# Mixer C's 31-tap convolution: 12 taps of two of the four tiles as multiply-adds on VectorE, and a sigmoid gate

### What does this kernel compute?

```python
def _dwconv(x, w, b, pad_left, pad_right):          # depthwise: one filter per channel
    ...
    return y + b.astype(x.dtype)

def _conformer_conv(xc, w, b, g, beta):             # D_C = 512, CONV_C_W = 31
    v = xc[..., :D_C] * jax.nn.sigmoid(xc[..., D_C:])
    half = (CONV_C_W - 1) // 2
    v = _dwconv(v, w, b, half, half).astype(jnp.float32)
    mu = jnp.mean(v, axis=-1, keepdims=True)
    var = jnp.mean(jnp.square(v - mu), axis=-1, keepdims=True)
    v = (v - mu) * lax.rsqrt(var + EPS) * g.astype(jnp.float32) + beta.astype(jnp.float32)
    return jax.nn.silu(v).astype(xc.dtype)

def _layer(...):
    h = _rmsnorm(x, norm_mix) * (1 + scale1) + shift1
    u = h @ w_in
    xa, ya, xb, xc = jnp.split(u, [D_A, 2 * D_A, 2 * D_A + D_B], axis=-1)
    ...
    out_c = _conformer_conv(xc, conv_c_w, conv_c_b, ln_c_g, ln_c_b)
    ...
```

### What does the change do?

For tiles 0 and 1 the diagonal weights hold 19 taps, for tiles 2 and 3 still 31. The other 12 taps of tiles 0 and 1 are instructions on DVE over all 1,280 tokens, which accumulate into the tile's float32 buffer (the first also adds the bias). DVE then adds PE's sum from PSUM, where ACT copied it out before. The taps are placed between the `glu` steps. The gate is `Sigmoid` where it was `Tanh` of half the argument, plus one, with a factor 0.5 later. Two small buffers move into another that is free at that time.

```diff
+TAPS = [19, 19, 31, 31]
...
             def conv_c(l, j):
                 b = ("dgC", l, j)
-                bv = wblk(b, 31)
+                bv = wblk(b, TAPS[j])
                 pe.wait_ge(*landed(b))
                 pe.wait_ge(*S["vph"].at(l, j, 1))
                 for c, (t0, W) in enumerate(CH):
                     g0, ng = CHSEG[c]
-                    bk = take("four", ("cc", l, j, c), S["vc"].at(l, j, c))
+                    bk = take("four", ("cc", l, j, c), S["vcd" if j < 2 else "vc"].at(l, j, c))
                     group(bk, W, [(bv[:, t, :], vpads[j % 2][:, g0:g0 + ng, t:t + 256])
-                                  for t in range(31)]).then_inc(*S["cc"].inc(l, j, c))
+                                  for t in range(TAPS[j])]).then_inc(*S["cc"].inc(l, j, c))
...
@@ ScalarE @@
-                act.activation(out=T1[:, t0:t0 + W], in_=ps[:, bank_of[("incv", l, j, c, 1)], 0:W], func=AF.Tanh,
-                               scale=0.5).then_inc(*S["tg"].inc(l, j, c))
+                act.activation(out=T1[:, t0:t0 + W], in_=ps[:, bank_of[("incv", l, j, c, 1)], 0:W],
+                               func=AF.Sigmoid, scale=1.0).then_inc(*S["tg"].inc(l, j, c))
...
-                act.wait_ge(*S["mA"].at(l, 7))
-                for c in range(3):
-                    conv_out(l, 0, c)
...
-                    conv_out(l, 1, c)
                     group_square(l, "A", 2 + c)
...
@@ VectorE @@
+            def glu(l, j, c):
...
+                dve.tensor_tensor(out=vpad[:, g0:g0 + ng, 15:271],
+                                  in0=T1[:, t0:t0 + W].rearrange("p (a b) -> p a b", a=ng, b=SEG),
+                                  in1=ps[:, bank_of[("incv", l, j, c, 0)], 0:W].rearrange("p (a b) -> p a b", a=ng, b=SEG),
+                                  op=ALU.mult).then_inc(*S["glu"].inc(l, j, c))
...
+            def taps(l, j, t0, t1):
+
+                v = vcs[j].rearrange("p (a b) -> p a b", a=NSEG, b=SEG)
+                dve.wait_ge(*S["vph"].at(l, j, 1))
+                for t in range(t0, t1):
+                    w = pvc("cct", l, (t - TAPS[j]) * 2 + j)
+                    if t == TAPS[j]:
+                        dve.tensor_scalar(out=v, in0=vpads[j][:, :, t:t + 256], scalar1=w, scalar2=pvc("ccb", l, j),
+                                          op0=ALU.mult, op1=ALU.add).then_inc(*S["tap"].inc(l, j, t))
+                    else:
+                        dve.wait_ge(*S["tap"].at(l, j, t - 1))
+                        dve.scalar_tensor_tensor(out=v, in0=vpads[j][:, :, t:t + 256], scalar=w, in1=v, op0=ALU.mult,
+                                                 op1=ALU.add).then_inc(*S["tap"].inc(l, j, t))
+
+            def conv_out(l, j):
+                dve.wait_ge(*S["tap"].at(l, j, 30))
+                for c, (t0, W) in enumerate(CH):
+                    dve.wait_ge(*S["cc"].at(l, j, c))
+                    dve.tensor_tensor(out=vcs[j][:, t0:t0 + W], in0=vcs[j][:, t0:t0 + W],
+                                      in1=ps[:, bank_of[("cc", l, j, c)], 0:W], op=ALU.add).then_inc(*S["vcd"].inc(l, j, c))
...
-                glu(l, 0)
-                glu(l, 1)
+                for c in range(3):
+                    glu(l, 0, c)
+                taps(l, 0, 19, 27)
+                glu(l, 1, 0)
+                glu(l, 1, 1)
+                taps(l, 0, 27, 31)
+                glu(l, 1, 2)
                 if l == 0:
                     mod_final(0, 2)
-                glu(l, 2)
+                conv_out(l, 0)
+                taps(l, 1, 19, 24)
+                glu(l, 2, 0)
+                taps(l, 1, 24, 28)
+                glu(l, 2, 1)
+                taps(l, 1, 28, 31)
+                glu(l, 2, 2)
                 recip(("B", l), None)
                 for c in range(3):
                     group_prep(("B", l), c)
+                conv_out(l, 1)
                 for i in range(4):
                     scale_group(l, "B", i)
-                glu(l, 3)
+                for c in range(3):
+                    glu(l, 3, c)
```

More of the change, by code:

```diff
@@ L30 @@
 PV_LAYER = [("nm", 16), ("nf", 16), ("caw", 32), ("cab", 8), ("ba", 16), ("bx", 16), ("lam", 16),
-            ("ccb", 4), ("lng", 4), ("lnb", 4), ("on", 16), ("bmod", 96)]
+            ("ccb", 4), ("lng", 4), ("lnb", 4), ("on", 16), ("bmod", 96), ("cct", 24)]
 PV_OFF = {}
@@ L42 @@
 HEAD = 1
-COLS = {"out1": 3072, "inB": 2048, "dgC": 31 * 128}
+TAPS = [19, 19, 31, 31]
+COLS = {"out1": 3072, "inB": 2048}
 def mods_after(l, at):
@@ L154, in ffn_of, with cols @@
     return b[1] if b[0] in ("gu", "down", "down5") else None
+def cols(b):
+    return TAPS[b[2]] * 128 if b[0] == "dgC" else COLS.get(b[0], BLK)
 class Sig:
@@ L179 @@
     "inb", "xbt", "y", "ycp", "p1", "mB",
-    "incv", "tg", "glu", "vph", "cc", "vc", "vcb", "vs", "lnm", "lnq", "lnv", "ln", "mC",
+    "incv", "tg", "glu", "vph", "tap", "cc", "vc", "vcd", "vcb", "vs", "lnm", "lnq", "lnv", "ln", "mC",
     "msc", "op", "tp", "xup",
@@ L229, in build_once @@
         lrup = sb("lrup", [128, L, 3, 16], F32)
-        cvt = sb("cvt", [128, 32], F32)
-        cvth = sb("cvth", [128, 32], F32)
         scv = sb("scv", [128, 32], BF16)
@@ L247, in build_once @@
         block = es.enter_context(nc.Block())
+        cvt, cvth = rstd[:, 1200:1232], rstd[:, 1232:1264]
         def f32(reg, off, *shape):
@@ L305, in wblk @@
         def wblk(b, k):
-            s, n = slot_of[b], COLS.get(b[0], BLK)
+            s, n = slot_of[b], cols(b)
             ap = wr[:, s, 0:n] if s < 3 else b16(mr, 6144 + 2048 * (s - 3), BLK)[:, 0:n]
@@ L344, in _ @@
         def _(sp):
-            sp.dma_start(out=cvt[:], in_=dr["cv"]).then_inc(*S["cv"].inc(by=16))
+            sp.dma_start(out=cvt, in_=dr["cv"]).then_inc(*S["cv"].inc(by=16))
             sp.dma_start(out=pv[:], in_=dr["pv"]).then_inc(*S["pv"].inc(by=16))
@@ L920, in conv_out @@
                 act.activation(out=vcs[j][:, t0:t0 + W], in_=ps[:, bank_of[("cc", l, j, c)], 0:W], func=AF.Identity,
-                               scale=0.5, bias=pvc("ccb", l, j)).then_inc(*S["vc"].inc(l, j, c))
+                               scale=1.0, bias=pvc("ccb", l, j)).then_inc(*S["vc"].inc(l, j, c))
             def group_square(l, g, i):
@@ L980, in ln_parts @@
                 t0, W = CH[c]
-                act.wait_ge(*S["vc"].at(l, j, c))
+                act.wait_ge(*S["vcd" if j < 2 else "vc"].at(l, j, c))
                 if j or c:
@@ L1035, in _ @@
             act.wait_ge(*S["cv"].at())
-            act.activation(out=cvth[:], in_=cvt[:], func=AF.Tanh, scale=0.5).then_inc(*S["scth"].inc())
+            act.activation(out=cvth, in_=cvt, func=AF.Tanh, scale=0.5).then_inc(*S["scth"].inc())
             act.wait_ge(*S["init"].at())
@@ L1245, in stage_ab @@
                     out_a(l, n)
-            def glu(l, j):
+            def glu(l, j, c):
                 vpad = vpads[j % 2]
-                if j >= 2:
+                t0, W = CH[c]
+                g0, ng = CHSEG[c]
+                if j >= 2 and c == 0:
                     dve.wait_ge(*S["cc"].at(l, j - 2, 2))
[L1252 to L1259, removed]
+                dve.wait_ge(*S["tg"].at(l, j, c))
+                dve.tensor_tensor(out=vpad[:, g0:g0 + ng, 15:271],
+                                  in0=T1[:, t0:t0 + W].rearrange("p (a b) -> p a b", a=ng, b=SEG),
+                                  in1=ps[:, bank_of[("incv", l, j, c, 0)], 0:W].rearrange("p (a b) -> p a b", a=ng, b=SEG),
+                                  op=ALU.mult).then_inc(*S["glu"].inc(l, j, c))
+                if c < 2:
+                    return
                 dve.wait_ge(*S["glu"].at(l, j, 2))
@@ L1399, in _ @@
             dve.wait_ge(*S["scth"].at())
-            dve.scalar_tensor_tensor(out=cvth[:], in0=cvth[:], scalar=1.0, in1=cvt[:], op0=ALU.add,
+            dve.scalar_tensor_tensor(out=cvth, in0=cvth, scalar=1.0, in1=cvt, op0=ALU.add,
                                      op1=ALU.mult).then_inc(*S["scv"].inc(1))
             dve.wait_ge(*S["scv"].at(1))
-            dve.tensor_scalar(out=scv[:], in0=cvth[:], scalar1=0.5, scalar2=None,
+            dve.tensor_scalar(out=scv[:], in0=cvth, scalar1=0.5, scalar2=None,
                               op0=ALU.mult).then_inc(*S["scv"].inc(2))
@@ L1542, in prepare_inputs @@
         put("lam", l, np.concatenate([_fm(np.asarray(lru_lam)[l, d], 8) for d in range(2)], axis=1))
+        ccw = np.asarray(conv_c_w[l], f32)
+        put("cct", l, np.concatenate([_fm(ccw[t], 4)[:, 0:2] for t in range(19, 31)], axis=1))
         put("ccb", l, _fm(conv_c_b[l], 4))
@@ L1566, in prepare_inputs @@
             w = np.asarray(conv_c_w, f32)[l][:, j * 128:(j + 1) * 128]
-            dg = ws[i][:, 0:31 * 128].reshape(128, 31, 128)
+            nt = TAPS[j]
+            dg = ws[i][:, 0:nt * 128].reshape(128, nt, 128)
             for ch in range(128):
-                dg[ch, :, ch] = w[:, ch]
-            ws[i][:, 0:31 * 128] = dg.reshape(128, 31 * 128)
+                dg[ch, :, ch] = w[0:nt, ch]
```

(1 more changed line is left out.)

### What does the profiler show before the change?

One profiled execution on the slowest core, in us unless ns is written; L12 is line 12 of the kernel. 1 busy time (PEld: TensorE's weight loads), 2 busy tenths in 40 slices (PEclk: granted clock), 3 DMA queues, 4 the chain that ended last, 5 costly groups with the idle time before them and its releaser, 6 DMA issues.

```text
span 3760.1 us, 56656 instructions; the slowest of 8 cores (3742.6 to 3760.1 us)
## 1 busy us (share of the span) xinstructions
PE 3484.5 (93%) x22898; PEld 1946.5 (52%) x22898; DVE 1350.1 (36%) x1942; ACT 881.3 (23%) x1383; POOL 166.1 (4%) x318
## 2 busy tenths in 40 slices
PE   1489899989999999999987999998999999999996
PEld 1255555545555555555553555554555555555553
DVE  1567615632213031221345772365131313121226
ACT  2277432330000000000047862235000000000003
POOL 0000000000000000000000000000000000000000
PEclk9999999999999999999998999999999999999998
DMA  9757845476665666566461344334333333333323
GB/s 210 134 96 135 165 103 108 82 129 118 109 116 101 118 110 115 107 114 117 82 179 32 61 80 109 80 69 85 62 58 66 57 68 57 63 61 58 66 45 114
DMA packets 67070, 361.04 MB, mean 96 GB/s; under 512 B 7808, under 2 KB 14336, under 8 KB 33024
## 3 DMA queue, kind: packets, MB, share of 16 engines
q0 software_dynamic: 45216, 304.21, 45.1%
q1 hardware_dynamic: 21600, 53.21, 4.4%
HBM read 640.51 MB, written 21.05 MB: 176 GB/s over the span
## 4 chain that ended last, share of the span: by engine, by line
PE 88%; DVE 4%; DMA 3%; ACT 2%; issue 2%; another core or an unknown queue 1%; SPq 0%; DVEq 0%; ACTq 0%; POOL 0%; POOLq 0%
PE ps L429 86%; DMA sb_x<-xT 1%; DMA sb_wr<-ws 1%; PE ps L477 1%; ACT sb_hb L809 1%; DMA sb_wr<-pstr 1%; DVE sb_x L1362 1%; PE ps L459 1%; DVE sb_x L1136 0%; DVE sb_x L1162 0%; DVE sb_m L1147 0%; ACT sb_x L862 0%; DVE sb_x L1182 0%; DVE sb_rstd L1147 0%
## 5 line engine op out<-in xcount | busy, mean ns | idle before, releaser
L429 PE MATMUL ps<-sb_hb,sb_wr 128*128 128x512 bf16 (+1 forms) x7776 | 1437.1, 346 | 33.7 <-DVE sb_rstd L1147 9.6
L429 PEld LDWEIGHTS ps<-sb_hb,sb_wr 128*128 128x128 bf16 x7776 | 761.5, 98 | 683.2 <-issue 51.1
L429 PE MATMUL ps<-sb_m,sb_wr 128*128 128x512 bf16 (+1 forms) x4584 | 855.7, 344 | 0.8 <-DMA sb_wr<-ws 0.7
L1162 DVE SCALAR_TENSOR_TENSOR sb_x<-ps,sb_modv,sb_x 128x512 f32<-128x512 f32 (+1 forms) x768 | 505.3, 661 | 514.1 <-PE ps L429 492.3
L1376 DVE TENSOR_TENSOR sb_m<-sb_m,ps 128x512 bf16<-128x512 f32 (+1 forms) x264 | 158.0, 599 | 1375.3 <-PE ps L429 1368.9
L429 PE MATMUL ps<-sb_hb,sb_m 128*128 128x512 bf16 (+1 forms) x3360 | 613.7, 345 | 19.1 <-ACT sb_hb L809 19.1
L1032 ACT ACTIVATE sb_m<-ps 128x512 f32<-128x512 f32 (+1 forms) x264 | 138.9, 527 | 2089.5 <-PE ps L429 2088.5
L429 PEld LDWEIGHTS ps<-sb_m,sb_wr 128*128 128x128 bf16 x4584 | 436.2, 98 | 368.1 <-issue 17.9
L429 PEld LDWEIGHTS ps<-sb_hb,sb_m 128*128 128x128 bf16 x3360 | 328.0, 98 | 300.0 <-issue 25.7
L429 PE MATMUL ps<-sb_m 128*128 128x512 bf16 (+1 forms) x1920 | 355.2, 343 | 0.0
L429 PEld LDWEIGHTS ps<-sb_m 128*128 128x128 bf16 x1920 | 182.5, 98 | 149.4 <-issue 2.3
(11 more groups left out here) (112 smaller groups left out, 1427.7 us busy)
## 6 DMA issues: line engine op xcount, KB each, us to landing
sb_wr<-ws POOLq DMA_DIRECT2D x173, 1024.0 KB, 9.8
sb_m<-ws POOLq DMA_DIRECT2D x83, 1024.0 KB, 9.6
sb_x<-xT SPq DMA_DIRECT2D x32, 640.0 KB, 22.2
sb_wr<-ws POOLq DMA_DIRECT2D x16, 768.0 KB, 6.9
sb_x<-xs SPq DMA_DIRECT2D x16, 640.0 KB, 12.1
sb_wr<-pstr POOLq DMA_DIRECT2D x8, 1024.0 KB, 8.9
xs<-sb_x SPq DMA_DIRECT2D x32, 256.0 KB, 7.1
yT<-sb_x SPq DMA_DIRECT2D x32, 256.0 KB, 2.5
```

Source lines behind the costliest of these rows:

```text
L429: ins = pe.matmul(out, lt, rh, start=(i == 0), stop=(i == len(pairs) - 1))
L1162: dve.scalar_tensor_tensor(out=x[:, ft, t0:t0 + W], in0=ps[:, bank, 0:W], scalar=modc(l, gate, ft, CJ[c]), in1=x[:, ft, t0:t0 + W], op0=AL ...
```

### What were the times without the change?

| | before |
|---|---|
| median of 3 runs | 3757.66 us (3754.65 to 3757.97) |
| profiled execution, its own time | 3761.67 us |
| its span, slowest core | 3760.1 us (cores 3742.6 to 3760.1) |
| PE busy | 3484.5 us, 93% |
| DVE busy | 1350.1 us, 36% |
| ACT busy | 881.3 us, 23% |
| chain that ended last | PE 88%, DVE 4%, DMA 3%, ACT 2% |
| granted TensorE clock, share of full speed | 0.980 to 0.982 by core |

### What was predicted before the run?

It took TensorE to bound the kernel where the change acts: 26.1 us removed, less waits, leaves about 10 us in layer 1 and 11 to 12 in layer 0, about 22 us, hence 3736 us, between 3729 and 3747.

### Did it help?

The edit hardly moved the run time (-0.4%).

| | before | after |
|---|---|---|
| median | 3757.66 us | 3742.16 us |
| ratio, with its 95% interval | | 0.996 (0.9943 to 0.9977), that is 8.6 to 21.4 us less |
| profiled execution, slowest core | 3760.1 us | 3740.6 us |
| the same, mean of the 8 cores | 3751.9 us | 3732.4 us |
| mean of the 8 cores, lowest to highest run | 3749.7 to 3753.5 us (12 runs) | 3730.3 to 3732.4 us (4 runs) |

What follows compares the result with a forecast made beforehand.

Steps and rivals of the forecast that it cites:

- Removed from TensorE: Mixer C's convolutions, tiles 0 and 1, both layers: 36 of 93 matmuls go, 6.5 us per tile, 26.1 us off the path.
- Twelve taps cost DVE about 19.4 us per tile: VectorE, tiles 0 and 1: chained float32 multiply-adds at 1.62 us each, fitting into idle stretches, but not everywhere.
- The way to slower: VectorE's shifted bfloat16 windows at twice the price, 3.2 us per tap: about 3803 us; chance of slower 0.07.
- The first eight taps delay a gate step: Layer 1, second projection's last chunk: gate slips from 2282.75 to about 2290, TensorE's wait for its bank costs about 1.6 us.
- the group preparation: Second tile: last taps push it to about 2327.4, TensorE wants its result near 2327.2 and waits about 1 us.
- Layer 1 keeps about 10 of its 13 us: Layer 1's net gain after TensorE's waits for the bank and the group preparation: about 10 us of 13.
- Layer 0 has modulation matmuls in between: Layer 0: these matmuls give the taps more room, so it keeps 11 to 12 us.
- The sum, about 22 us: Both layers' net gain together: layer 1 about 10 us plus layer 0 11 to 12 us.

### Why was the prediction right, and where it was not?

The prediction was 3736 us, between 3729 and 3747; 3742.16 us was measured, with 8.6 to 21.4 us as the interval of the gain. The range held, though the gain came out smaller than the 22 us forecast. The main cause is shown: 144 convolution matmuls, worth 26.1 us, left TensorE, the engine that everything waits for in mixer C's stretch (from its first projection matmul to the first update behind the output projection). With these matmuls removed and only one of the 12 multiply-adds (taps) of each tile left on DVE, the stretches of the two layers shortened by 13.3 and 12.9 us, 26.2 in sum. With all 12 taps, as in the change, 5.3 us of that in layer 0 and 2.0 us in layer 1 come back as waits of TensorE and slower matmuls behind them. With the gate alone changed the time stayed (ratio 1.0017, 0.9995 to 1.004), and with the taps on DVE but no matmul removed the kernel was 2 to 11 us slower.

Point by point:

- *Removed from TensorE, 36 of 93 matmuls in 16.85 us, 6.5 us per tile, 26.1 us in all, on the path.* Right: the first convolution of layer 1 fell from 17.01 to 10.49 us, and the kernel with one tap per tile on DVE shortened by 26.2 us in the two stretches.
- *Twelve taps cost DVE about 19.4 us per tile.* Right: the first tile's took 13.2 and 6.5 us in layer 1, 19.7 us. The way to slower, a doubled price for shifted bfloat16 windows, did not come: one tap takes 1552 ns, against 1551 ns for the float32 multiply-add it was priced by. The Trainium skill, page "VectorE: DVE Perf Modes", section on the TRN2 errata, gives (N + 151) / 0.96 ns for a float32 addition of two tensors, an estimate of 1491 ns for 1280 elements. This kernel's additions and products of that size took 1481 to 1494 ns, so the trace agrees.
- *The first eight taps delay a gate step and TensorE waits about 1.6 us for its bank.* Right: 1.75 us in layer 1, 2.10 us in layer 0. The wait vanished with one tap per tile.
- *In the second tile the group preparation (factors of the group norm that DVE makes ready for TensorE) comes about 1 us late.* Too high: about 0.3 us in layer 1 on the slowest core, by the starts of its matmuls.
- *Layer 1 keeps about 10 of its 13 us.* Right: 10.9 us. The bank wait was a little longer than forecast and the group preparation cost less; in part the two cancel.
- *Layer 0 has modulation matmuls in between, more room, and keeps 11 to 12.* This step failed: it kept 8.1 us. In the second tile the room was there, TensorE had no wait. In the first tile the modulation matmuls give DVE no room, since they stand behind the delayed projection and wait for DVE themselves: two additions that finish an earlier part of the modulation stood behind the last four taps. So layer 0 gave back 5.3 us and not 1 to 2: 2.1 us at the bank, 1.7 us at the modulation, where the wait rose from 2.2 to 4.34 us on six of eight cores and to 2.7 us on two, 3.9 us on the mean, and the rest ahead of these waits and in the convolution behind them. Behind this wait the first convolution ran slower on the six cores, on core 0 at a granted clock of 0.50 for its first 4 us; but that is mostly old: it took 1.1 us longer than layer 1's in the kernel before and 1.5 us longer after the change, on the mean of the cores. With the additions moved ahead of the taps both were gone, the old part too, and layer 0's stretch shortened by 6.5 us, to 143.6 us, level with layer 1's 143.9 us. Late weights were no part of it: inside the stretch TensorE waited for no DMA on any core, and the wait for weights just ahead of it stayed (mean 1.7 us before, 1.8 us after).
- *The sum, about 22 us.* By the stretches it is 8.1 + 10.9 = 19.0 us, and the mean of the cores fell by 19.5 us. The missing 3 us are layer 0's. The median's 15.5 us is lower still; it is the slowest core of each run, and 19 us lies within its interval, so this remainder needs no cause of its own, and none is shown.

On the clock the Trainium skill, page "TensorE: Matmul & The Clock Gate", Part 1, says that the throttled clock is the default and that activity releases it. The trace of core 0 agrees: granted clock 0.50, that is 1.2 of 2.4 GHz, after 5 us in which TensorE was busy for 0.66 us, and 1.00 where the wait was taken away. Why the same 2.2 us wait before the change was followed by a slow convolution on five cores and by a fast one on three stays open.

### What carries over to other kernels?

Work taken from the engine that sets the end counts in full only as long as no step that this engine waits for queues up behind the new work on the engine that takes it. Before moving work, list every instruction of the receiving engine that stands behind it and releases something, short ones too: here two additions that take 0.24 us together cost layer 0 about 2 us, as much as the delayed gate step did. Put those ahead of the new work; here that made layer 0's stretch 6.5 us shorter. The change also spreads its chains between the gate steps; no run here shows what another split would do.

### What did the runs show of the hardware?

A short wait can cost twice, but not each one does. After the change the 4.34 us wait on the modulation, on six cores, was followed on each by a convolution of 12.2 to 12.8 us instead of 10.5. On the two other cores the shorter wait for the bank ahead of it, 2.10 us, had already been followed by slow matmuls, 5.3 us for 32 instead of 3.65, and the convolution behind the modulation's 2.7 us ran at full speed. In the kernel before, a wait of 2.2 us was followed by a convolution that was 1.3 to 2.9 us too long on five cores and by one of 17.0 us on three. Behind the waits of 1.75 us in layer 1 the matmuls lost nothing on any core: 3.65 us for the 32, 10.49 us for the 57. Core 1 of the kernel after, timeline of PE, layer 0, as one of those two:

```profile
469.12 5.31 PE L436 MATMUL ps<-sb_hb,sb_wr 128*128 128x256 bf16 x32 [2.10 <-DVE sb_m L1258]
477.12 0.94 PE L436 MATMUL ps<-sb_scv,sb_wr 128*128 128x2 bf16 x32 [2.69 <-DVE sb_modv L1110]
477.92 10.48 PE L436 MATMUL ps<-sb_m,sb_wr 128*128 128x512 bf16 x57
```

A chain of dependent taps does not run at the pace of its instructions. Four taps in a row, each waiting for the one before, take 6.51 us, (6.51 - 1.55) / 3 = 1.65 us from start to start, while four independent scalings of the same size (1546 ns each) take 5.94 us, 1.46 us from start to start. The scalings write bfloat16 where the taps write float32, so the two rows differ in more than the waits, though one instruction of either takes nearly the same (1546 and 1552 ns). The timeline of DVE in the kernel after:

```profile
2296.99 6.52 DVE L1281 SCALAR_TENSOR_TENSOR sb_x<-sb_m,sb_pv,sb_x 128x1280 f32<-128x1280 bf16 x4
...
2328.38 5.94 DVE L1160 SCALAR_TENSOR_TENSOR sb_m<-sb_m,sb_pv,sb_rstd 128x1280 bf16<-128x1280 bf16 x4 [1.50 <-ACT sb_rstd L807]
```

The first tap of a tile, a multiply-add with two scalars and one tensor, was no cheaper than the others with two tensors: 1602 ns against 1552 ns.
